# Reordering the opening of the two feed-forward stages of a hybrid decoder layer: weight sums, token-tile roundings and products

**Profiler page.** The page is one execution under the profiler, slowest core; times in us unless marked ns, Lnnn a source line. Parts: engine busy times, 40 slices in busy tenths (PEclk is TensorE's granted clock), DMA queues, the critical chain, the costliest instruction groups (busy, mean ns, idle before and its releaser), DMA issues. The chain is left out here.

```text
span 2024.6 us, 29594 instructions
## 1 busy us (share of the span) xinstructions
PE 1962.7 (97%) x11245; PEld 1798.6 (89%) x11245; DVE 1066.7 (53%) x1687; ACT 664.1 (33%) x996; POOL 937.9 (46%) x459
## 2 busy tenths in 40 slices
PE   7999999999999999999999999999999999999997
PEld 7999999999788879999797567899999999978885
DVE  7444444444877871001565635744444444487787
ACT  5222222222432252111145544422232232243324
POOL 4654665554543432221453423556456656444423
PEclk9999999999999999999999999999999999999998
DMA  4334434337855322111124012233443443685532
GB/s 164 127 129 174 150 126 172 133 126 238 319 181 175 125 81 71 42 41 31 38 80 162 20 42 109 79 127 126 144 182 126 145 160 126 219 318 190 170 119 88
DMA packets 101069, 272.27 MB, mean 134 GB/s; under 512 B 17919, under 2 KB 22527, under 8 KB 95615
## 3 DMA queue, kind: packets, MB, share of 16 engines
q1 hardware_dynamic: 100991, 271.21, 38.9%
HBM read 188.34 MB, written 82.84 MB: 134 GB/s over the span
## 5 line engine op out<-in xcount | busy, mean ns | idle before, releaser
L701 POOL TENSOR_TENSOR f_w_low<-f_w_raw,f_w_hi 128x1024 fp32r<-128x1024 f32 x86 | 211.5, 2460 | 393.9 <-DVE f_s_raw L969 392.1
L799 PE MATMUL bank<-x_hi,f_w_hi 128*128 128x320 f32 (+1 forms) x1008 | 321.8, 319 | 1.2 <-ACT f_part L579 1.2
L800 PE MATMUL bank<-x_low,f_w_hi 128*128 128x320 f32 (+1 forms) x1008 | 321.8, 319 | 0.0
L801 PE MATMUL bank<-x_hi,f_w_low 128*128 128x320 f32 (+1 forms) x1008 | 321.4, 319 | 0.0
L707 POOL TENSOR_TENSOR f_s_low<-f_s_raw,f_s_hi 128x1024 fp32r<-128x1024 f32 x84 | 218.7, 2604 | 0.0
L799 PEld LDWEIGHTS bank<-x_hi,f_w_hi 128*128 128x128 f32 x1008 | 189.8, 188 | 1.8 <-ACT f_part L579 1.8
L800 PEld LDWEIGHTS bank<-x_low,f_w_hi 128*128 128x128 f32 x1008 | 189.8, 188 | 0.0
L801 PEld LDWEIGHTS bank<-x_hi,f_w_low 128*128 128x128 f32 x1008 | 189.7, 188 | 0.0
L767 POOL TENSOR_TENSOR f_T_low<-f_T_raw,f_hi_T 128x1024 fp32r<-128x1024 f32 x40 | 102.9, 2574 | 139.4 <-ACT f_hi_T L579 139.4
L1070 DVE TENSOR_TENSOR acc<-acc,bank 128x512 f32<-128x512 f32 x184 | 117.7, 680 | 37.3 <-PE bank L916 27.9
L1007 DVE TENSOR_TENSOR f_part<-bank,f_part 128x384 f32<-128x384 f32 x42 | 23.4, 558 | 208.8 <-PE bank L801 208.8
(11 more groups left out here) (324 smaller groups left out, 4845.5 us busy)
## 6 DMA issues: line engine op xcount, KB each, us to landing
f_w_raw<-ffn_in SPq DMA_DIRECT2D x86, 512.0 KB, 5.0
h_rows<-f_h_full SPq DMA_DIRECT2D x44, 544.0 KB, 6.1
h_sums_rows<-f_h_sums SPq DMA_DIRECT2D x20, 1056.0 KB, 9.0
f_d_sums<-ffn_in SPq DMA_DIRECT2D x20, 1024.0 KB, 7.9
d_sums_rows<-f_d_sums SPq DMA_DIRECT2D x20, 1024.0 KB, 6.5
f_S_raw<-h_sums_rows SPq DMA_DIRECT2D x40, 512.0 KB, 3.8
f_T_raw<-d_sums_rows SPq DMA_DIRECT2D x40, 512.0 KB, 4.9
f_A_raw<-h_rows SPq DMA_DIRECT2D x30, 512.0 KB, 3.8
```

The source lines that it names most:

```text
L701: pool.tensor_tensor(flat(b_.w_lo[s][j]), flat(raw), flat(b_.w_hi[s][j]).bitcast(F32), SUB)\
L799: pe.matmul(out, hi[k], x_hi[k], start=first and k == 0, stop=False, skip_group_check=not first)
L800: pe.matmul(out, hi[k], x_lo[k], start=False, stop=False, skip_group_check=not first)
L801: mm = pe.matmul(out, lo[k], x_hi[k], start=False, stop=k == last, skip_group_check=not first)
```

**Timings so far.**

| what | value |
|---|---|
| time, median of 3 runs (lowest, highest) | 2025.65 us (2022.28, 2026.39) |
| profiled execution: its time, its span | 2026.39 us, 2024.6 us |
| TensorE matmul busy | 1962.7 us (97%) |
| VectorE, ScalarE, GpSimd busy | 53%, 33%, 46% |
| granted TensorE clock, mean | 0.99 |
| opening of the first FFN, opening of the second | from 0 us to about 62, from about 1279 us to 1333 |
| VectorE reads a 384-column bank and adds (L1007), mean | 558 ns |

**Reference program.**

```python
D_MODEL = 1024
D_FF = ((8 * D_MODEL // 3 + 127) // 128) * 128      # 2816

def _swiglu(x, w_gate, w_up, w_down):
    return (jax.nn.silu(x @ w_gate) * (x @ w_up)) @ w_down

def _decoder_layer(x, ...):
    x = _layer_norm(DN_ALPHA * x + 0.5 * _swiglu(x, f1g, f1u, f1d), ln_g[0], ln_b[0])
    m, s_new, new_k, new_v = _mixer(x, w_in, w_out, gn_w, sinks, ret_state, k_buf, v_buf)
    x = _layer_norm(DN_ALPHA * x + m, ln_g[1], ln_b[1])
    x = _layer_norm(DN_ALPHA * x + 0.5 * _swiglu(x, f2g, f2u, f2d), ln_g[2], ln_b[2])
    return x, s_new, new_k, new_v
```

**Change tried.** In both FFNs the four weight sums of tile 1 (first_sums, second_sums) move later in the order of VectorE and ScalarE, behind work on the tokens or on tile 0, and in the second FFN ahead of the ninth token tile's high and low part. The opening products run as P5, P7, P6, P4 and no longer P6, P7, P5, P4, with the token operands and the split halves of the weight sums prepared in the matching order. The transposes of the ninth token tile run before G2 and no longer inside U1. The load of weight tile 1 of the first FFN is issued after the wait for the small constants and no longer before it.

```diff
     def vector_low(dve, n):
-        dve.wait_ge(hi_done, 6 + max(n, 2))
+        dve.wait_ge(hi_done, 6 + n)
+        if n == 1:
+            dve.wait_ge(summed, 3)
...
-    OPENING = ("P1", "P2", "G2", "U2", "P6", "P7", "P5", "P4", "P3")
+    OPENING = ("P1", "P2", "G2", "U2", "P5", "P7", "P6", "P4", "P3")
...
     def sync(sp):
         if first_norm:
             for t in (0, 3, 5):
                 sp.wait_ge(*first_norm.kept(t))
+        else:
+            load_tile(sp, 1, 1)
...
         split_tile(pool, 1, 1, GATE)
         split_tile(pool, 1, 1, UP)
+        split_sums(pool, 1, 1, 2)
         split_sums(pool, 1, 1, 0)
-        split_sums(pool, 1, 1, 2)
...
-        OPENING_LO = {"P1": 1, "P2": 1, "G2": 1, "U2": 2, "P4": 2, "P6": 3, "P7": 3, "P5": 4, "P3": 4}
+        OPENING_LO = {"P1": 1, "P2": 1, "G2": 1, "U2": 2, "P4": 2, "P5": 3, "P3": 3, "P6": 4, "P7": 4}
...
         @block.sync
             load.sync_last(sp)
-            ffn1.sync_second_tile(sp)
             load.sync_small(sp)
             ffn1.sync(sp)
...
         @block.scalar
             ffn1.first_silu(act, 1)
-            ffn1.second_sums(act)
             load.scalar_sum(act, 2)
             load.scalar_sum(act, 3)
+            ffn1.second_sums(act)
             ffn1.first_silu(act, 2)
...
             norm2.high(act, 7)
+            ffn2.second_sums(act)
             norm2.high(act, 8)
-            ffn2.second_sums(act)
-            norm2.extra_high(act, 2)
+            norm2.extra_high(act, 0)
             norm2.extra_high(act, 1)
             ffn2.first_silu(act, 2)
-            norm2.extra_high(act, 0)
+            norm2.extra_high(act, 2)
             norm2.extra_high(act, 3)
...
         @block.vector
             load.vector_last(dve)
-            ffn1.first_sums(dve)
             load.vector_sums(dve)
             ffn1.first_multiply(dve, 1)
-            load.vector_low(dve, 2)
+            ffn1.first_sums(dve)
+            load.vector_low(dve, 0)
             load.vector_low(dve, 1)
             ffn1.first_multiply(dve, 2)
-            load.vector_low(dve, 0)
+            load.vector_low(dve, 2)
             load.vector_low(dve, 3)
...
             ffn2.first_multiply(dve, 0)
+            norm2.low(dve, 7)
+            ffn2.first_multiply(dve, 1)
             ffn2.first_sums(dve)
-            norm2.low(dve, 7)
             norm2.low(dve, 8)
-            ffn2.first_multiply(dve, 1)
-            norm2.extra_low(dve, 2)
+            norm2.extra_low(dve, 0)
             norm2.extra_low(dve, 1)
             ffn2.first_multiply(dve, 2)
-            norm2.extra_low(dve, 0)
+            norm2.extra_low(dve, 2)
             norm2.extra_low(dve, 3)
...
         @block.tensor
-            ffn2.tensor(pe, before={"G1": lambda pe: norm2.turn(pe, 6), "U1": lambda pe: norm2.turn(pe, 7)},
-                        within={"U1": lambda pe: norm2.turn(pe, 8)})
+            ffn2.tensor(pe, before={"G1": lambda pe: norm2.turn(pe, 6), "U1": lambda pe: norm2.turn(pe, 7),
+                                    "G2": lambda pe: norm2.turn(pe, 8)})
```

More of the change, by code:

```diff
@@ L320, in wait_x @@
     def wait_x(pe, name, k):
-        if name in ("P6", "P7", "P5", "P4"):
-            pe.wait_ge(lo_done, 6 + ("P6", "P7", "P5", "P4").index(name))
+        if name in ("P5", "P7", "P6", "P4"):
+            pe.wait_ge(lo_done, 6 + ("P5", "P7", "P6", "P4").index(name))
         elif name == "G0" and k % HALF_K == 0:
@@ L507, in sync_second_tile @@
     def sync_second_tile(sp):
-        if room:
-            sp.wait_ge(*room)
+        sp.wait_ge(*room)
         load_tile(sp, 1, 1)
@@ L768, in low_right, with direct @@
             .then_inc(right_lo, 1)
-    def direct(pe, name, within=None):
+    def direct(pe, name):
         j, c = "GU".index(name[0]), int(name[1])
@@ L784, in direct @@
             pe.matmul(out, b_.w_lo[0][j][:, k, :], x_hi[k], start=False, stop=False)
-        if within:
-            within(pe)
         for k in range(KT):
@@ L819, in tokens, with tensor @@
         return tuple([t[:, k, c] for k in range(k0, k1)] for t in (xh, xl))
-    def tensor(pe, before={}, within={}):
+    def tensor(pe, before={}):
         STEADY_LO = {"P1": 1, "P2": 1, "G2": 1, "P6": 2, "P7": 2, "P4": 3, "U2": 3, "P5": 4, "P3": 4}
-        OPENING_LO = {"P1": 1, "P2": 1, "G2": 1, "U2": 2, "P4": 2, "P6": 3, "P7": 3, "P5": 4, "P3": 4}
+        OPENING_LO = {"P1": 1, "P2": 1, "G2": 1, "U2": 2, "P4": 2, "P5": 3, "P3": 3, "P6": 4, "P7": 4}
         def ready(f, name):
@@ L851, in tensor @@
             pe.wait_ge(*past(gu_hi, 2 if name[0] == "G" else 4))
-            direct(pe, name, within.get(name))
+            direct(pe, name)
         for name in OPENING:
-            if name in ("P6", "P7", "P5", "P4"):
+            if name in ("P5", "P7", "P6", "P4"):
                 wait_x(pe, name, 0)
@@ L1371, in extra_high @@
         hi, low, raw = self.extra_parts(n)
-        if n == 2:
+        if n == 0:
             act.wait_ge(*self.kept(3))
@@ L1384, in extra_low @@
         hi, low, raw = self.extra_parts(n)
-        dve.wait_ge(*self.past(self.hi_done, TOKEN_TILES + (2, 1, 0, 3).index(n) + 1))
+        dve.wait_ge(*self.past(self.hi_done, TOKEN_TILES + n + 1))
         if n == 2:
@@ L2831, in wait_x2 @@
     def wait_x2(pe, name, k):
-        if name in ("P6", "P7", "P5", "P4"):
-            pe.wait_ge(*norm2.past(norm2.lo_done, TOKEN_TILES + ("P6", "P7", "P5", "P4").index(name) + 1))
+        if name in ("P5", "P7", "P6", "P4"):
+            pe.wait_ge(*norm2.past(norm2.lo_done, TOKEN_TILES + ("P5", "P7", "P6", "P4").index(name) + 1))
         elif name == "G1" and k == 0:
```

**Forecast.** TensorE, busy for 97% of the span, was taken as the bound, so only its waits count. 1.6 (P1) + 6.2 (G2) + 3.8 (both openings) = 11.6 us gave 2037.2 us, range 2032.0 to 2041.5.

**After the run.** New time over old: 1.0081, so slower.

The changed kernel took 2040.18 us (median of 4 runs, 2039.71 to 2043.13) against 2025.91 us (2022.28 to 2026.39) for the kernel before: ratio 1.0081, 95% interval [1.0068, 1.0093], slower. By the ratio that is 16.4 us, by the medians 14.3 us. The profiled execution took 2037.6 us with a span of 2035.8 us, 11.2 us more than the span before. That pair is at its two ends: 2026.39 us was the slowest of the four runs of the kernel before, and 2037.6 us the fastest of all 22 recorded runs of the changed kernel (2037.6 to 2044.11 us), so the two spans lie closer together than the kernels do.

A forecast was written before the change was run, and what follows sets the result against it.

The forecast's parts named there:

- P1 of the first FFN waits for GpSimd: First FFN: GpSimd's split of the gate tile waits for the later sums, so P1 starts at about 37.4 us: +1.6 us.
- G2 of the second waits for the ninth token tile: Second FFN: the ninth tile's rounding follows the late sums, so G2 starts near 1305.4 and not 1299.2 us: +6.2 us.
- P4 and P3 wait longer behind the new order of products: Both openings: longer waits before P4 and P3, +1.9 us in each, 3.8 us in all.
- The wait before P3: Both openings: the sums after P7's read push the old wait of 2.40 us to about 2.9 us.
- GpSimd's later splits: After the delays: these splits and the extra operands have room, so nothing is added for them.
- P4's own wait: Both openings: P6 comes straight before P4, so two VectorE reads (0.56 us each) and hand-overs stand bare: 1.4 us.
- The late load of weight tile 1: First FFN: the later tile loads should still land before ScalarE wants them at 24.6 us.

**Why the predicted sum was too small.**

The prediction was 2037.2 us, 11.6 us slower, from three things: P1 of the first FFN waits for GpSimd, G2 of the second waits for the ninth token tile, and P4 and P3 wait longer behind the new order of products. The direction and all three places were right, and so was the size of most of the waits; why P3 waits longer was not. The sum was too small: the ratio gives 16.4 us (13.8 to 18.8 by its interval), the two openings in the traces 15.2 us.

**The main cause** of the slowdown is that in the second FFN ScalarE rounds the four weight sums (2.00 us), and VectorE forms them, ahead of the ninth token tile, whose low part G2 needs, and that the sums themselves stand behind a multiply that waits for U1. TensorE stands idle for 5.95 us before G2 and then runs 16 matmuls at half clock. With this part alone put into the kernel before, it took 2032.34 instead of 2023.64 us, ratio 1.0046 [1.0032, 1.0059]. In the changed kernel, with the ninth tile put back ahead of the sums, the wait fell to 1.50 us, the half clock went, and the second opening was 5.96 us shorter in the trace.

**G2's wait, forecast 6.2 us, was well sized.** From the first matmul of G0 to that of G2 it was 19.65 us before and 25.48 after, 5.8 more. The multiply, the sums, ScalarE's rounding of them and that of the tile came one behind the other as forecast, and the 0.4 us less is small remainders.

**The half clock after it was left out, and that is the first step that failed.** The prediction counted the wait and took for granted that TensorE goes on at the old speed. The granted clock fell from 1.00 to 0.50 while it was idle, and 0.50 is the 1.2 GHz level; the six groups of G2 and U2 took 9.12 us from G2's start to P1 (1305.20 to 1314.32) instead of 7.12 (1299.17 to 1306.29): 2.0 us. P1's row in the kernel before:

```profile
1306.29 0.34 PE L799 MATMUL bank<-x_hi,f_w_hi 128*128 128x384 f32 x1
```

The trace of before had a warning: behind its own 2.40 us wait before P3 of the first FFN the clock was 0.50 for some 3.3 us. That idleness is the cause was shown by filling the wait in the changed kernel with 30 discarded matmuls: G2 started as late but at 1.00, and its first two groups took 1.41 and 1.33 us and not 2.47 and 2.31. The Trainium skill, page "TensorE: Matmul & The Clock Gate", section "Part 1: The HAM clock gate", says that the array is throttled by default and that activity releases it; the trace agrees, with 0.50 after the idle stretch and 1.00 again from 1310 us on.

**The wait before P3 was undersized, the second step that failed.** Forecast was that the sums that follow P7's read push the wait from 2.40 to about 2.9 us in each FFN, and that GpSimd's later splits cost nothing; measured was 3.54. The sums pushed nothing themselves: VectorE's first addition (L999, then L1000) starts 0.04 us after P4's last matmul in both kernels. VectorE has to do an addition, a multiply and another addition between P4 and P3. The multiply reads two SBUF operands, and GpSimd's first split of tile 2, which starts as soon as tile 2's sums are there, runs at that moment. With P6 straight before P4, VectorE reads P6 and P7 only then, so tile 2's sums and the split come later against P4. GpSimd's and VectorE's timelines, of the kernel before and then of the changed one:

```profile
55.68 2.38 POOL L701 TENSOR_TENSOR f_w_low<-f_w_raw,f_w_hi 128x1024 fp32r<-128x1024 f32 x1 [10.60 <-DVE f_s_raw L969]
...
56.64 0.56 DVE L999 TENSOR_TENSOR f_part<-bank,f_part 128x384 f32<-128x384 f32 x1 [1.10 <-PE bank L801]
57.30 1.17 DVE L1002 TENSOR_TENSOR f_h_full<-f_h_full,f_part 128x384 f32<-128x384 f32 x1
```

```profile
60.31 2.36 POOL L704 TENSOR_TENSOR f_w_low<-f_w_raw,f_w_hi 128x1024 fp32r<-128x1024 f32 x1 [11.24 <-DVE f_s_raw L970]
...
60.77 2.32 DVE L1003 TENSOR_TENSOR f_h_full<-f_h_full,f_part 128x384 f32<-128x384 f32 x1
```

In both the multiply ends 0.4 us after GpSimd's split (58.47 and 58.06; 63.09 and 62.67). Before it began 1.6 us into the split and took 1.17 us, now it begins 0.5 us into it and takes 2.32: 1.15 us more, and 1.12 in the second FFN (1.20 to 2.32), which is the growth of the wait. The Trainium skill, page "SBUF — State Buffer", section "SBUF: two separate sides", calls the port pair that the two share an exclusive lock that is held for a whole instruction. These rows agree with it: the multiply ends only behind the split, wherever in the split it began. With the old order of products in the changed kernel, the wait before P4 went and that before P3 was 2.40 us again, 4.9 us less in both openings.

**P4's own wait and P1's were right.** P4 waited 1.43 us (forecast 1.4) for two VectorE reads behind P6. P1 of the first FFN started 1.7 us later, behind GpSimd's split, which took 3.8 us beside VectorE; forecast was 1.6, though a start at 37.4 and not 35.9 us makes 1.5. The forecast took VectorE's second token sum (L302) at 1.75 us, where the row of before has 3.85, beside GpSimd; ahead of the split, where it now stands, it took 1.76. With the first FFN's sums put back ahead of the token sums, P1 started at 35.94 us, but the first opening was only 0.93 us shorter, because the half clock behind P3's wait lasted longer. The late load of weight tile 1 cost nothing, as forecast: ScalarE began to round the tile at 24.71 us, against 24.57 before, and the load is not in any wait of TensorE.

**The sum again.** First opening: 1.7 for P1, 1.4 for P4, 1.1 for P3, together 4.2 of the 4.6 measured. Second: 5.8 for G2, 2.0 for the clock, 2.5 for P4 and P3, together 10.3 of 10.6. Against the forecast of 11.6 the clock adds 2.0 us and P3 1.3, and G2's wait takes 0.4 off; the rest of the 3.6 us is small remainders.

**What stays open.** In the changed kernel with the ninth tile put back ahead of the sums, the two openings stand 9.7 us above the kernel before, but the timed ratio was 1.0074 [1.0057, 1.0091], 15 us. The seven runs of the kernel before on that chip lie in two groups, four at 2020.5 to 2021.9 us and three at 2024.7 to 2025.7, so its median falls into the lower one, while its traced execution took 2026.39 us. And the stretch between the two openings, the same code everywhere, took 1209.9 us in one traced execution and 1213.8 to 1214.4 in the other seven. That this explains all of the difference wasn't shown. The kernel before with the late sums of the second FFN alone was timed 9.3 us slower, against 7.55 for the second opening in its trace, which its interval (6.5 to 11.9 us) holds.

**What to carry to other kernels.**

When work is reordered on an in-order engine, follow every item that now stands ahead of the one that the busiest engine waits for, and what each of them waits for itself: here a multiply that waits for U1, the sums and their rounding all slid ahead of the rounding of one tile, 0.6 us. A new wait of several us on TensorE costs more than its length; look at the granted clock behind the waits that the trace of before has and add what the work behind it loses. Order products that share a bank so that another product stands between the read of one and the write of the next: without it P4 stood 1.43 us, and with the old order put back it didn't wait.

**What the runs showed of the hardware.**

The granted clock also falls after shorter waits, and not each time. In the kernel before it was 0.50 from 1330 to 1333 us, behind the second FFN's wait of 2.42 us before P3. In the changed kernel with the ninth tile ahead of the sums, its transposes inside U1, the old order of products and the first FFN's sums early, the first FFN's P3 waited 2.38 us and the clock stayed at 1.00; TensorE's stretch there:

```profile
60.00:61.00 1.00, 1.00 (x6) 1.00 0.00 0
61.00:62.00 1.00, 1.00 (x7) 1.00 0.00 0
```

The same stretch in the kernel before, after a wait of 2.40 us:

```profile
60.00:61.00 1.00, 1.00 (x5) 0.62 0.00 0
61.00:62.00 1.00, 1.00 (x5) 0.50 0.00 0
```

So the cost of one wait differs between executions by what the half clock takes, here 3.3 us of work at half rate, 1.6 us. The same shows in the middle of the kernel, where the change does nothing. TensorE's stretch from 1000 to 1005 us before, and then after:

```profile
1000.00:1005.00 5.00, 5.00 (x18) 0.50 0.02 3
```

```profile
1000.00:1005.00 5.00, 5.00 (x86) 1.00 0.21 63
```

Between 994 and 1011 us the changed kernel's profiled execution won back 3.3 us on the kernel before's, with no change to the code there. A single pair of spans (11.2 us here) can thus be 4 us away from what a change costs; the openings, compared one by one, gave the 15.2 us.
